# The order in which weight places refill: the third residual place moves from eighth to last in the cycle

**Profiler page.** The page is one execution under the profiler, slowest core; times in us unless marked ns, Lnnn a source line. Parts: engine busy times, 40 slices in busy tenths (PEclk is TensorE's granted clock), DMA queues, the critical chain, the costliest instruction groups (busy, mean ns, idle before and its releaser), DMA issues.

```text
span 976.5 us, 12013 instructions; the slowest of 8 cores (956.6 to 976.5 us)
## 1 busy us (share of the span) xinstructions
PE 829.4 (85%) x5044; PEld 512.7 (53%) x5044; DVE 321.1 (33%) x549; ACT 271.2 (28%) x471; POOL 57.9 (6%) x85
## 2 busy tenths in 40 slices
PE   2998999999999999998899888999766666666666
PEld 1777898888878887766685534333211111111111
DVE  3667766557355655434456201000000000000000
ACT  5754666444534453332342111100000000000000
POOL 0311000002100002000001100000000000000000
PEclk9999999999999999999899856888999999999999
DMA  8635666463333432129259954999999999999997
GB/s 280 199 111 163 209 210 201 121 182 107 108 114 100 120 103 66 50 78 319 89 151 333 341 202 140 328 348 345 333 333 351 345 327 350 343 340 334 350 344 274
DMA packets 40967, 223.12 MB, mean 228 GB/s; under 512 B 5467, under 2 KB 5723, under 8 KB 21201
## 3 DMA queue, kind: packets, MB, share of 16 engines
q1 hardware_dynamic: 37760, 216.55, 67.3%
q10 hardware_dynamic: 3153, 5.80, 2.4%
HBM read 221.77 MB, written 0.56 MB: 228 GB/s over the span
## 4 chain that ended last, share of the span: by engine, by line
PE 57%; DMA 33%; DVE 6%; ACT 2%; issue 1%; SPq 0%; ACTq 0%; DVEq 0%
PE psum L621 11%; PE psum L608 11%; PE psum L609 9%; PE psum L610 9%; DMA split_raw<-in_w_gate_up 6%; DMA big_raw<-in_w_gate_up 4%; DMA split_raw<-in_w_down 4%; DMA own_raw<-in_w_gate_up 4%; DMA tokens<-in_w_down 3%; DMA w_raw<-in_w_down 3%; DMA big_raw<-in_w_down 3%; DMA tokens<-in_w_gate_up 3%; DMA w_raw<-in_w_proj 2%; PE psum L881 2%; DMA tokens<-in_x 2%; PE psum L865 2%
## 5 line engine op out<-in xcount | busy, mean ns | idle before, releaser
L608 PE MATMUL psum<-x_hi,w_hi 128*128 128x512 f32 x384 | 161.3, 420 | 0.0
L1327 DVE TENSOR_TENSOR w_lo<-w_raw,w_hi 128x1024 fp32r<-128x1024 f32 (+1 forms) x128 | 136.0, 1063 | 72.4 <-ACT w_hi L1024 72.1
L609 PE MATMUL psum<-x_lo,w_hi 128*128 128x512 f32 x384 | 151.6, 395 | 0.0
L610 PE MATMUL psum<-x_hi,w_lo 128*128 128x512 f32 x384 | 151.5, 395 | 0.0
L1024 ACT ACTIVATE w_hi<-w_raw 128x1024 fp32r<-128x1024 f32 (+1 forms) x128 | 117.8, 921 | 91.2 <-PE psum L627 36.3
L1622 DVE TENSOR_TENSOR act_prod<-psum,work 128x256 f32<-128x256 f32 x11 | 4.7, 424 | 334.5 <-ACT work L1307 334.5
L1302 ACT ACTIVATE work<-psum,small 128x512 f32<-128x512 f32 x11 | 7.6, 687 | 278.3 <-PE psum L621 278.3
L608 PEld LDWEIGHTS psum<-x_hi,w_hi 128*128 128x128 f32 x384 | 73.1, 190 | 19.5 <-issue 4.4
L610 PEld LDWEIGHTS psum<-x_hi,w_lo 128*128 128x128 f32 x384 | 72.8, 190 | 16.5
L609 PEld LDWEIGHTS psum<-x_lo,w_hi 128*128 128x128 f32 x384 | 73.1, 190 | 11.2
L621 PE MATMUL psum<-big_raw,work 128*64 128x512 f32 x232 | 57.1, 623 | 23.2 <-DMA big_raw<-in_w_gate_up 23.2
(11 more groups left out here) (287 smaller groups left out, 1103.8 us busy)
## 6 DMA issues: line engine op xcount, KB each, us to landing
w_raw<-in_w_proj SPq DMA_DIRECT2D x108, 512.0 KB, 4.6
big_raw<-in_w_gate_up SPq DMA_DIRECT2D x29, 1024.0 KB, 32.7
big_raw<-in_w_down SPq DMA_DIRECT2D x19, 1024.0 KB, 33.3
tokens<-in_w_gate_up SPq DMA_DIRECT2D x17, 1024.0 KB, 32.4
split_raw<-in_w_gate_up SPq DMA_DIRECT2D x12, 1024.0 KB, 31.4
extra_raw<-in_w_gate_up SPq DMA_DIRECT2D x10, 1024.0 KB, 33.5
out_raw<-in_w_gate_up SPq DMA_DIRECT2D x9, 1024.0 KB, 34.4
big_raw<-in_w_out SPq DMA_DIRECT2D x8, 1024.0 KB, 12.9
```

Of the source, the lines that this page charges most:

```text
L608: mm(dst, ahi, bhi, start=first, stop=False)
L609: mm(dst, ahi, blo, start=False, stop=False)
L610: return mm(dst, alo, bhi, start=False, stop=last)
L1327: tt(w_lo[:, s], raw_unit(u), w_hi[:, s].bitcast(F32), ALU.subtract).then_inc(lo_done, 1)
```

**Old kernel.**

| | before |
|---|---|
| time, median of 3 runs | 978.15 us (975.08 to 1025.07) |
| the profiled execution's own time | 978.34 us |
| span of its slowest core (core 1) | 976.5 us |
| spans of all cores | 956.6 to 976.5 us |
| PE busy (TensorE matmul) | 829.4 us, 85% |
| DVE busy (VectorE) | 321.1 us, 33% |
| ACT busy (ScalarE) | 271.2 us, 28% |
| HBM read | 221.77 MB, 228 GB/s over the span |
| chain that ended last | PE 57%, DMA 33%, DVE 6% |

**Task.**

```python
u = rms_norm(h, norm_mix[l])
p = u @ w_in[l]
...
o_fox = forgetting_attention(fq, fk, fv, log_f).reshape(b, t, FOX_W)
o_gdn = gated_deltanet(gqkv, gz, ga, gb, gdn_conv[l], gdn_a_log[l], gdn_dt_bias[l], gdn_out_norm[l])
...
o_mem = memory_attention(mq, mk, mv).reshape(b, t, MEM_W)
mix = jnp.concatenate([o_fox, o_gdn.astype(o_fox.dtype), o_mem], axis=-1)
h = h + mix @ w_out[l]
gate, up = jnp.split(rms_norm(h, norm_ffn[l]) @ w_gate_up[l], 2, axis=-1)
h = h + (jax.nn.silu(gate) * up) @ w_down[l]
```

**Modification.** The order of the places from the 22nd block on. Blocks 0 to 20 of the 148 go to the 7 early and 14 freed places, as before. From block 21 on the cycle was early, late, freed, and is now early, freed, late. So `part2` takes block 42 first, not block 28, and blocks 28 to 41 each go one place sooner in the cycle: block 28 to `big0`, whose former block is block 7, and so on to block 35 in `big7`, block 36 in `ring0` and block 37 in `split0`. The order of the blocks is the same.

```diff
@@ -167,7 +167,7 @@
 def place_of(i):
 
     first = len(EARLY_PLACES) + len(FREED_PLACES)
-    return PLACES[i] if i < first else (EARLY_PLACES + LATE_PLACES + FREED_PLACES)[(i - first) % len(PLACES)]
+    return PLACES[i] if i < first else (EARLY_PLACES + FREED_PLACES + LATE_PLACES)[(i - first) % len(PLACES)]
```

**Outcome.** Faster: a run takes 1.4% less time than it did.

The kernel took 964.05 us (median of 4 runs, 963.36 to 981.98) against 978.82 us before (median of 4, 975.08 to 1025.07). The ratio is 0.9859, with a 95% interval of 0.9822 to 0.9897: 1.4% faster. The highest run on either side was a disturbed one, and the ratio leaves both out. The profiled execution took 963.77 us; the span of its slowest core, core 6, is 961.9 us.

A forecast was written before the change was run, and what follows sets the result against it. It took weight transfers after the delta rule as the bound: 120 x 3.08 = 370 us before against 10 + 111 x 3.08 = 352 us after, a gain of about 18 us, hence 960 us, range 954 to 969.

The forecast's parts named there:

- transfers set the end: After the delta rule, DMA engines are full at 340 GB/s, 3.08 us per 1 MB block; PE busy 129 of 196 us.
- the matmuls would catch up: PE, with a third of its time idle later, catches up with the loads well before the end.
- about 18 us: Forecast gain: 120 blocks from 597.8 us take 370 us; 10 us plus 111 blocks from 607.8 us take 352 us.
- the sum: Remaining loads at 3.08 us each: 120 x 3.08 = 370 before against 10 + 111 x 3.08 = 352 us after.
- an idle stretch of some 10 us after the delta rule: Continuous transfers resume at 607.8 us, not 597.8 us, since block 37 needs a block of the next stage used.
- filled too little of the idle time: Seven blocks, 21.6 us of transfer, land in idle time before about 598 us, but not all of it is kept.
- too high a rate: Loads after the delta rule were taken at 340 GB/s, 3.08 us per 1 MB block, for 111 blocks.
- The strongest way to the other side: Added traffic stretches the delta rule's last 50 us by 25 us, giving about 985 us; slower had chance 0.04.

**Why the prediction was right.**

**The main cause.** One load stood at the head of SyncE's queue and waited 50.1 us for the delta rule's small tiles to come free. The loads issued before it ran out at about 575 us; until 598 us the DMA engines stood idle (share 0.04 in 575 to 590 us), in a kernel whose last 300 us wait for weights. With the cycle changed, the loads that can go earlier do (eight of them between 557 and 599 us on the slowest core), and the share there is 0.99. That this is the cause, and not where the blocks land, was shown by leaving every block in its old place and issuing only seven loads ahead of the waiting one: 961.34 us against 975.16 us, a ratio of 0.9858, against 0.9859 for the whole change. The effect follows the number of blocks: with three of them ahead of the wait the time fell by 8.9 us (9.2 by 3.08 us for each 1 MB block at 340 GB/s), with seven more put behind the wait it rose by 22.2 us (21.6). The low clock of the slowest core in the profile before (a mean of 0.952) is not what was won back: the seven runs of the kernel before beside which 961.34 us was measured had 0.966 to 0.981 on their slowest cores, and the gain there was 13.8 us.

**The bound.** The prediction said that transfers set the end, and that the matmuls would catch up. They do: with the change the time from the first load into `big0`, the first of the freed places, to the end of the span is 451.2 to 453.8 us on all eight cores, although the delta rule's last matmul comes at 579 us on the first core and at 593 us on the last. Before, it was 453.8 to 471.3 us. The chain that ended last leaves the matmuls for the loads at 651 us.

**The size.** It forecast about 18 us and 960 us, 954 to 969, with the highest chance, 0.56, on a change within 2%; the medians differ by 14.8 us, at 964 us, 1.4% less. In the two profiled executions the stretch from the first load into `big0` to the end shrank by 17.5 us on the slowest core (471.3 to 453.8), close to the forecast, but in part by luck, as the next paragraph shows. What the sum left out is that the time is that of the slowest of eight cores, and that this is another core afterwards (which one it is differs from run to run). In the profile before, it was core 1, whose delta rule ran at a granted clock of 0.50, the 1.2 GHz level, from 570 to 600 us, and so had the longest gap, about 24 us; its loads began at 505.2 us. With the gaps gone, the length of the delta rule no longer matters, and a core that begins its loads late sets the time: core 6, at 508.1 us. 17.5 - 2.9 = 14.6 us, the difference of the two spans. Cores 2 and 7, which had the shortest gaps (about 11 us), gained nothing: their spans went from 957.8 to 961.6 us and from 956.6 to 957.9 us, while their first load into `big0` came 4.1 and 2.8 us later, so that the stretch behind it shrank by only 0.3 and 1.5 us. The mean of the eight spans fell by 6.4 us, that of the slowest core by 14.6.

**Two terms that were off and nearly cancelled.** The prediction kept an idle stretch of some 10 us after the delta rule, until places of the next stage come free; the trace shows none (a DMA share of 0.99 to 1.01 from 590 to 610 us): the loads issued late in the delta rule were still moving when the next could go. So nearly all of the 24 us of idle time was filled, and yet the stretch shrank by 17.5 us only. Part of the other 6.7 us is seen: before, core 1 finished its loads while its neighbour, core 0, was ending (core 0 moved 170, then 45 GB/s), at 377 to 424 GB/s from 955 to 965 us where 340 is its rate beside a busy neighbour, worth (37 + 84) x 5 / 340 = 1.8 us; and the rate was 338 instead of 340 GB/s in this execution, worth 2.7 us over some 450 us. The remaining 2 us were not traced. The prediction filled too little of the idle time and took too high a rate for what followed; that the two together came out near 17.5 us is luck. That the gain is idle time filled is not.

**The strongest way to the other side**, that the added traffic would slow the delta rule's small steps, did not come about: with and without the traffic the same stretch took 76.5 and 76.4 us on cores at nearly full clock.

**What to carry to other kernels.**

In a queue that issues in order, a wait costs what stands behind it: put the transfer whose place comes free last behind all those that can go sooner. A wait at the head of the queue is harmless while issued loads still move (here 5.4 us of it left no gap) and costs idle time once they have run out (here seven more blocks behind it cost 22.2 us, where their transfers take 21.6 us), so read it beside the DMA share of the same stretch. When cores finish at different times, count the gain on the slowest core and ask which core is slowest afterwards.

**What the runs showed of the hardware.**

A core's loads run faster while its neighbour loads nothing. Stretches of the kernel before, of core 0 and then of core 1, in the same columns as above:

```profile
590.00:595.00 5.00, 5.00 (x18) 1.51 (x14) 1.18 (x2) 0.72 (x2) 0.41 (x2) 0.65 0.96 388
595.00:600.00 5.00, 4.89 (x22) 1.83 (x22) 1.56 (x3) 0.72 (x2) 0.00 (x0) 0.81 1.02 429
...
690.00:940.00 250.00, 163.32 (x685) 44.23 (x680) 2.54 (x6) 7.11 (x13) 0.00 (x0) 1.00 1.00 341
```

```profile
590.00:595.00 5.00, 4.16 (x36) 3.79 (x36) 0.00 (x0) 0.65 (x4) 0.00 (x0) 0.50 0.00 0
595.00:600.00 5.00, 3.43 (x10) 1.70 (x12) 0.65 (x3) 0.68 (x3) 0.00 (x0) 0.50 0.07 10
...
690.00:940.00 250.00, 163.60 (x686) 44.60 (x682) 2.97 (x7) 7.50 (x14) 0.00 (x0) 1.00 1.00 340
```

While core 1 still waited for its delta rule, core 0 drew 388 to 429 GB/s; side by side, from 690 to 940 us, they have 341 and 340. The DMA share reads 0.96 to 1.02 in both cases, so a full share does not tell which rate is had. In the run that put `part2` behind three freed places, core 1 had 420 GB/s from 590 to 600 us while core 0 had 152. So a gap on one core is partly used by its neighbour, which is one reason why the cores with short gaps gained nothing when the others' gaps were filled: core 2's 400 GB/s from 590 to 600 us before is worth 1.8 us of its gap of about 11 us. Its later rate, 342 GB/s before and 338 after, is worth about 5 us more over 450 us; the rest was not traced. The Trainium skill, "HBM Reference", section "Specifications (TRN2)", says that the two cores of a pair share one memory domain, about 358 GB/s each when both stream and about 425 GB/s for one alone; this case's traces agree on the lone rate (388 to 429 GB/s) and show less for two, 337 to 343 GB/s on the eight cores of the five profiles (690 to 940 us).

The second surprise is the spread before the change: the delta rule's end lay at 579 us on core 7 and at 596 us on core 1, which ran it at a granted clock of 0.81 (540 to 560 us, a mean) and then 0.50 (570 to 600 us, the 1.2 GHz level), after PE had been busy without a break from 512 to 537 us. Why the clock of one core fell lower than that of another was not tried.
